# Moving a compression GEMM out of an attention loop and padding its queries to 128 rows

**Profile.** One profiled execution on the slowest core, in us unless ns is written; L12 is line 12 of the kernel. 1 busy time (PEld: TensorE's weight loads), 2 busy tenths in 40 slices (PEclk: granted clock), 3 DMA queues, 4 the chain that ended last, 5 costly groups with the idle time before them and its releaser, 6 DMA issues.

```text
span 2558.4 us, 31001 instructions
## 1 busy us (share of the span) xinstructions
PE 2403.7 (94%) x11349; PEld 1959.8 (77%) x11349; DVE 1538.6 (60%) x1962; ACT 1245.3 (49%) x1686; POOL 88.9 (3%) x177
## 2 busy tenths in 40 slices
PE   7888999999999999998899988899999979899998
PEld 6766888878888788896688777688777757688777
DVE  5655545555456655566555564656887644656886
ACT  5433444444434443444344443545776533546775
POOL 2200000000000000010000020000000110000000
PEclk9979999999999999998999989899999969899999
DMA  6410555415555455551155631556998310556996
GB/s 217 153 57 17 181 183 194 165 69 178 192 185 179 151 192 184 176 170 39 66 169 192 213 132 50 192 186 232 364 361 319 111 48 34 197 188 249 357 362 242
DMA packets 222112, 457.20 MB, mean 179 GB/s; under 512 B 16168, under 2 KB 122956, under 8 KB 221996
## 3 DMA queue, kind: packets, MB, share of 16 engines
q1 hardware_dynamic: 221484, 455.23, 50.9%
q0 software_dynamic: 448, 0.41, 0.1%
q10 hardware_dynamic: 64, 0.02, 0.0%
HBM read 454.55 MB, written 1.05 MB: 178 GB/s over the span
## 4 chain that ended last, share of the span: by engine, by line
PE 32%; DVE 8%; DMA 6%; ACT 5%; issue 1%; SPq 0%; POOL 0%; DVEq 0%; ACTq 0%
PE bank L845 7%; PE bank L847 6%; PE bank L846 6%; DVE tail L1822 5%; DMA raw<-in_moe_w_down_dram 3%; ACT head L1376 3%; PE bank L1311 2%; DMA side<-in_moe_w_up_dram 2%; PE bank L1313 2%; PE bank L1315 2%; PE bank L993 1%; PE bank L1011 1%; PE bank L929 1%; PE bank L933 1%; PE bank L931 1%
## 5 line engine op out<-in xcount | busy, mean ns | idle before, releaser
L1822 DVE TENSOR_TENSOR tail<-raw,head 128x2048 fp32r<-128x2048 f32 (+4 forms) x267 | 604.8, 2268 | 307.4 <-ACT head L1376 306.4
L1376 ACT ACTIVATE head<-raw 128x2048 fp32r<-128x2048 f32 (+4 forms) x267 | 501.0, 1877 | 239.0 <-PE bank L847 154.9
L845 PE MATMUL bank<-head,xh 128*128 128x512 f32 (+3 forms) x1512 | 591.7, 391 | 25.3 <-DVE xl L1891 13.1
L847 PE MATMUL bank<-head,xl 128*128 128x512 f32 (+3 forms) x1512 | 584.7, 387 | 0.0
L846 PE MATMUL bank<-tail,xh 128*128 128x512 f32 (+3 forms) x1512 | 584.0, 386 | 0.0
L1973 DVE TENSOR_TENSOR tail<-raw,head 128x2048 fp32r<-128x2048 f32 x120 | 275.1, 2292 | 196.7 <-ACT head L1503 196.7
L845 PEld LDWEIGHTS bank<-head,xh 128*128 128x128 f32 x1512 | 285.8, 189 | 83.7 <-issue 14.5
L847 PEld LDWEIGHTS bank<-head,xl 128*128 128x128 f32 x1512 | 285.4, 189 | 56.4
L846 PEld LDWEIGHTS bank<-tail,xh 128*128 128x128 f32 x1512 | 286.0, 189 | 53.5
L1503 ACT ACTIVATE head<-raw 128x2048 fp32r<-128x2048 f32 x120 | 229.9, 1916 | 100.8 <-PE bank L933 100.8
L845 PE MATMUL bank<-head,slot_xh 128*128 128x512 f32 x640 | 256.1, 400 | 2.5 <-DVE prob L2455 1.3
(11 more groups left out here) (361 smaller groups left out, 2800.7 us busy)
## 6 DMA issues: line engine op xcount, KB each, us to landing
raw<-in_moe_w_gate_dram SPq DMA_DIRECT2D x98, 512.0 KB, 4.8
raw<-in_moe_w_up_dram SPq DMA_DIRECT2D x98, 512.0 KB, 6.2
raw<-in_moe_w_down_dram SPq DMA_DIRECT2D x92, 512.0 KB, 5.3
raw<-in_ffn_w_gate_dram SPq DMA_DIRECT2D x88, 512.0 KB, 3.7
raw<-in_ffn_w_up_dram SPq DMA_DIRECT2D x88, 512.0 KB, 4.6
raw<-in_ffn_w_down_dram SPq DMA_DIRECT2D x88, 512.0 KB, 3.8
side<-in_moe_w_down_dram SPq DMA_DIRECT2D x36, 512.0 KB, 5.1
side<-in_moe_w_gate_dram SPq DMA_DIRECT2D x30, 512.0 KB, 4.8
```

Of the source, the lines that this page charges most:

```text
L845: nc.tensor.matmul(y, x0, cols(head), start=start, stop=False)
L847: return nc.tensor.matmul(y, x1, cols(head), start=False, stop=stop)
L1376: nc.scalar.activation(head[:, n % RING, 0:width], raw_at(n)[:, 0:width], ACT.Copy).then_inc(head_made, 1)
L1822: nc.vector.tensor_tensor(tail[:, s, 0:width], raw_at(n)[:, 0:width], head[:, s, 0:width].bitcast(F32), ALU.subtract).then_inc(tail_made, 1)
```

**Starting point.**

| | us |
|---|---|
| median of 3 runs | 2561.98 (2559.38 to 2564.37) |
| profiled execution | 2560.1 |
| its span, first to last instruction | 2558.4 |
| PE busy in the span | 2403.7 (94%) |
| DVE busy | 1538.6 (60%) |
| ACT busy | 1245.3 (49%) |
| POOL busy | 88.9 (3%) |
| mean granted TensorE clock | 0.964 |

**Computes.**

```python
q, k_c, v_c, k_s, v_s, k_w, v_w, gates = split(h @ w_in)      # 16 heads of 64, 4 groups
def compress(kv, pos, w1, w2):                                 # 15 blocks of 32 tokens
    blk = kv[:, cmp_idx] + pos
    return gelu(blk.reshape(..., 32 * 64) @ w1) @ w2
kc, vc = compress(k_c, ...), compress(v_c, ...)
p_cmp = masked_softmax(q @ kc.T, cmp_end <= t);  o_cmp = p_cmp @ vc
o_slc = causal attention of q over k_s, v_s     # 4 blocks, top 16: all of them are selected
o_win = causal attention of q over k_w, v_w     # the window of 512 holds all 256 tokens
o = (g0 * o_cmp + g1 * o_slc + g2 * o_win) @ w_out
```

**Change tried.**

- Queries are written into `z` in another column order (`qdst`), so that one transpose holds a head of an even group above and one of an odd group below. Each group of four query transposes is copied twice, into `qT` scaled by `parity[:, 0:1]` (1/8 on rows 0 to 63, zero below) and into `q_odd` scaled by `parity[:, 1:2]` (the reverse). Scores contract over all 128 rows, against keys of two groups. POOL's doubling of selected and window keys goes. MoBA's queries are treated the same way.
- `key_pairs` holds for each pair of groups 16 columns of compressed keys, then the 256 selected keys. A job of branch 1 has 16 more score columns, masked by `causal_cmp` (414 columns in place of 384). DVE copies them out of PSUM into `cs`, unit by unit, and the row maximum and exponentials read the rest. The separate compressed scores and their mask go.
- The transposed probabilities of every unit are copied by ACT, in all attention loops.
- The compression GEMM is now the stage `nsa_compress`, behind C, with its loads on SP and steps on ACT and DVE in the same place; `nsa_split` runs between the two pieces of C, gelu between the two of D (`nsa_gelu`), the hidden transposes behind E (`nsa_hidden`), keys and values between the two pieces of F (`nsa_keys_values`). Selected keys are turned behind D with the queries (4 transposes), window keys in iteration 4 of the loop (4 transposes).

```diff
+        q_odd = {"nsa": kT[:, 0:8, :], "moba": kT[:, 8:16, :]}
...
+        key_pairs = over_tile("key_pairs", [P, 2, NCMP + S], at_kT + 4 * 8 * S, F32)
...
+                qdst = lambda t, c, w: zdst(t, c, w).rearrange("p (r g d) -> p g r d", r=NSA_R, g=2)
...
-                    e["gemm_in"](w_in, 0, KD, [(0, 512)], zdst)
+                    e["gemm_in"](w_in, 0, KD, [(0, 512)], qdst)
                     if i == 0:
                         e["norm_memory_keys"]()
                     e["nsa_blocks"](j)
-                    e["gemm_in"](w_in, 0, KD, [(512, 512)], zdst)
+                    e["gemm_in"](w_in, 0, KD, [(512, 512)], qdst, between=lambda: e["nsa_split"](j))
                     if i == 0:
                         e["memory_keys"]()
-                    e["nsa_split"](j)
-                    e["gemm_in"](w_in, 0, KD, [(1536, 358)], zdst)
+                    e["nsa_compress"](j)
+                    e["gemm_in"](w_in, 0, KD, [(1536, 358)], zdst, between=lambda: e["nsa_gelu"](j))
                     e["nsa_queries"](j)
                     e["gemm_in"](w_in, 0, KD, [(1894, 358)], zdst)
-                    e["nsa_keys"](j)
-                    e["gemm_in"](w_in, 0, KD, [(2252, 356)], zdst)
+                    e["nsa_hidden"](j)
+                    e["gemm_in"](w_in, 0, KD, [(2252, 356)], zdst, between=lambda: e["nsa_keys_values"](j))
                     e["nsa"](j)
...
+        def key_spans(unit):
+
+            return [(lo + q["extra"], hi) for q, (lo, hi) in zip(unit, score_spans(unit))]
...
+                g = n // NSA_R
+                k, side_of = (n // 2, n % 2) if branch is None else (4 * (g // 2) + n % NSA_R, g % 2)
+                queries = (q_odd["moba" if branch is None else "nsa"] if side_of else qT)[:, k, :]
...
+                        keys = kT[:, k, 0:nk]
...
+                        keys = key_pairs[:, g // 2, 0:extra + nk] if branch == 1 else kT[:, 12 + g // 2, 0:nk]
...
+        def flips_of_queries(part, blocks):
+
+            return [([b for k in (2 * f, 2 * f + 1) for b in blocks(k)],
+                     ((qT[:, 2 * f:2 * f + 2, :], parity[:, 0:1]), (q_odd[part][:, 2 * f:2 * f + 2, :], parity[:, 1:2])), P, None)
+                    for f in range(4)]
...
-                            nc.tensor.matmul(s[:, 0:3 * P], identb[:, :], causal[:, :], start=True, stop=False)
-                        for t, (q, (lo, hi)) in enumerate(zip(unit, spans(unit))):
+                            nc.tensor.matmul(s[:, 0:score_spans(unit)[1][1]], identb[:, :], mask_of(unit), start=True, stop=False)
+                        for t, (q, (lo, hi)) in enumerate(zip(unit, score_spans(unit))):
...
+            def nsa_compress(j):
+                y = bank[7][:, :].rearrange("p (k n) -> p k n", k=2)
+                for s, v in c.readers[3]:
+                    pe.wait_ge(s, v)
+                pe.wait_ge(blocks_tail, j + 1)
+                for kind in range(2):
+                    for b in range(2):
+                        pe.wait_ge(tail_made, c.piece + 1)
+                        r = c.piece % RING
+                        for jj in range(8):
+                            q = 8 * b + jj
+                            ins = three(y[:, kind, :], blocks_h[:, q * P:(q + 1) * P], blocks_l[:, b, jj * P:(jj + 1) * P],
+                                        lambda x: x[:, r, jj * 256:(jj + 1) * 256], q == 0, q == 15)
+                        ins.then_inc(piece_used, 1)
+                        c.piece += 1
+                c.readers[3] = [(hidden_copied, j + 1)]
...
+                flips(flips_nsa()[1][0:4])
+                pe.wait_ge(act_z_read, c.act_z)
+                pe.wait_ge(dve_z_read, c.dve_z)
+                flips(flips_nsa()[1][4:5])
...
                 attend("nsa", heads_of_64(1) + heads_of_64(2),
-                       {1: block_piece(0, 0), 2: block_piece(0, 1), 3: block_piece(1, 0), 4: block_piece(1, 1),
-                        7: late_keys(0), 8: late_keys(1), 10: hidden, 12: keys_values, 14: late_keys_in, 15: scores,
+                       {1: chunks_read, 4: late_keys, 15: late_keys_in,
                         21: probsT(0), 23: probsT(1), 25: output(0), 26: output(1), 27: output(2), 28: output(3)})
...
-                    if 2 <= i < len(units) + 2 and u % 2 == 0:
+                    if 2 <= i < len(units) + 2:
                         w = spans(units[i - 2])[1][1]
                         act.wait_ge(probT_ready, u + 1)
                         wait(act, pv_ready, u - 1)
-                        nc.scalar.activation(probsT_of(u)[:, 0:w], bank[4][:, 0:w], ACT.Copy).then_inc(act_probT_copied, 1)
+                        nc.scalar.activation(probsT_of(u)[:, 0:w], bank[4 + u % 2][:, 0:w], ACT.Copy).then_inc(probT_copied, 1)
                 c.job += len(units)
...
+                        w = unit[0]["extra"] + unit[0]["nk"]
+                        if unit[0]["extra"]:
+                            count(nc.vector.tensor_copy(cs[:, :, unit[0]["head"], :], score_bank(part, u)[:, 0:2 * w]
+                                                        .rearrange("p (t x) -> p t x", t=T)[:, :, 0:NCMP]))
...
-                    u = c.job + i - 2
-                    if 2 <= i < len(units) + 2 and u % 2:
-                        w = spans(units[i - 2])[1][1]
-                        dve.wait_ge(probT_ready, u + 1)
-                        wait(dve, pv_ready, u - 1)
-                        nc.vector.tensor_copy(probsT_of(u)[:, 0:w], bank[5][:, 0:w]).then_inc(dve_probT_copied, 1)
```

More of the change, by code:

```diff
@@ L612, in plan_moe, with plan_in @@
             raw_slot.extend(n % (RING + 1) for n in range(3 * N_EXPERT))
-        def plan_in(w, k0, K, chunks, dst, gelu=False, back=1, defer=False):
+        def plan_in(w, k0, K, chunks, dst, gelu=False, back=1, defer=False, between=None):
             kp = min(K, 4)
@@ L657, in load, with gemm_in @@
                     sp.dma_start(dst, src).then_inc(piece_loaded[raw_slot[n]], 16)
-            def gemm_in(w, k0, K, chunks, dst, gelu=False, back=1, defer=False):
+            def gemm_in(w, k0, K, chunks, dst, gelu=False, back=1, defer=False, between=None):
                 kp = min(K, 4)
@@ L877, in gemm_in @@
                         chunk_piece(k0, K, k, width)
+                        if between and not k:
+                            between()
                     c.chunk_read(gelu)
@@ L1040, in nsa @@
                 pe.wait_ge(dve_z_read, dve_n)
-                def block_piece(kind, b):
-                    def run():
-                        if not kind and not b:
-                            pe.wait_ge(act_z_read, c.act_z)
-                            pe.wait_ge(dve_z_read, c.dve_z)
-                        pe.wait_ge(tail_made, c.piece + 1)
-                        pe.wait_ge(blocks_tail, j + 1)
-                        s = c.piece % RING
-                        for jj in range(8):
-                            q = 8 * b + jj
-                            ins = three(bank[(3, 7)[kind]][:, 0:256], blocks_h[:, q * P:(q + 1) * P],
-                                        blocks_l[:, b, jj * P:(jj + 1) * P],
-                                        lambda r: r[:, s, jj * 256:(jj + 1) * 256], q == 0, q == 15)
-                        ins.then_inc(piece_used, 1)
-                        c.piece += 1
-                    return run
@@ L1097, in scores @@
-                def scores():
-                    pe.wait_ge(cmp_kv_copied, j + 1)
-                    for t in range(T):
-                        for n in range(8):
-                            ins = nc.tensor.matmul(bank[3][:, t * 256 + n * 32:t * 256 + (n + 1) * 32],
-                                                   qT[:, n, t * P:(t + 1) * P],
-                                                   kcT[:, n // 2, :, :].rearrange("p r c -> p (r c)"), start=True, stop=True)
-                    ins.then_inc(cmp_scores, 1)
+                pe.wait_ge(cmp_kv_copied, j + 1)
@@ L1459, in chunk_out, with gemm_in @@
                     r = T * norm + t
-                    nc.scalar.activation(dst(t, c0, width), bank[pair + t][:, 0:width], ACT.Gelu if gelu else ACT.Copy,
-                                         scale=rstd[:, r:r + 1]).then_inc(act_z_read, 1)
+                    y = dst(t, c0, width)
+                    nc.scalar.activation(y, as_dst(bank[pair + t][:, 0:width], y), ACT.Gelu if gelu else ACT.Copy, scale=rstd[:, r:r + 1]).then_inc(act_z_read, 1)
                 c.chunk_read(gelu)
-            def gemm_in(w, k0, K, chunks, dst, gelu=False, back=1, defer=False):
+            def gemm_in(w, k0, K, chunks, dst, gelu=False, back=1, defer=False, between=None):
                 kp = min(K, 4)
```

307 lines of the change are left out of this document (152 added, 155 removed).

**Estimate beforehand.** TensorE was taken to set the time over the whole span; 2558.4 + 15.8 + 14.5 (projections) − 35.9 − 42.9 (NSA loops) − 4.7 (MoBA) − 1.0 (MLA) = 2504.2 us span, 2508 as a median, range 2490 to 2532.

**Effect.** The kernel now needs 2.3% less time.

The changed kernel takes 2504.14 us (median of four runs, 2498.88 to 2509.14), the kernel before 2563.18 in the same comparison: a ratio of 0.977, interval 0.9746 to 0.9795. Run a second time (`after_again`) it took 2507.27, ratio 0.9768 (0.9753 to 0.9784). The profiled execution took 2498.88 us, its span is 2497.1, against 2560.1 and 2558.4 before: 61.3 us of span.

A forecast was written before the change was run, and what follows sets the result against it.

The forecast's parts named there:

- the step on the clock: NSA loops: some clock falls stay, 12 us at 1.2 GHz in each layer, costing half, 6 us.
- Padding: Attention scores over 128 rows: the stop on either side goes, PE's MoBA unit falls from 2.16 to 1.80 us.
- The four terms of the unit: MoBA unit on PE: mask 0.16, scores 0.65, three transposes 0.32, probabilities by values 0.67; sum 1.80 us.
- The ACT chain: MoBA and window units: maximum, exponentials and ACT's copy in series set two periods of 3.70 us, 1.85 a unit.
- MoBA's gain: MoBA loop: 13 steady units by 0.31 us and two or three early ones, 4.7 us less.
- The loop: 83: Each NSA loop: 76.8 us at the high clock plus 6 for cold time, 83, against 118.9 and 125.9 before.
- the full-clock sum: Each NSA loop at the high clock: fill, units, outputs, late keys, softmax and drain add to 76.8 us.
- the fill: Start of each NSA loop, up to unit 4 with no GEMM beside it: 6.5 us.
- the rival "no cold stretch": NSA loops: clock stays up as in MoBA, 6.5 us less a layer, 2494.5 us in all; chance 0.15.
- The projections: Projection stretches with the moved GEMM and wait: 41.6 us (+14.5) in the first NSA layer, 42.0 (+15.8) in the second.
- the starving rival: Moved GEMM: head and tail run serially, 1.5 us more in each of eight pieces, 2519 us; chance 0.14.
- MLA: −1 forecast: MLA loop: two iterations lose a DVE copy, about 0.49 us each, ahead of the output PE waits for; −1 us.

The follow-up runs named there:

- copy_first: Changed kernel with ACT's copy of the probabilities of unit i-2 placed ahead of its exponentials of unit i, in all attention loops; 2502.44 us.
- rows64: Changed kernel with padding alone undone: MoBA and NSA scores contract again over the 64 rows of the head; 2524.29 us.
- copies_in_turn: Changed kernel with transposed probabilities copied by ACT for even and DVE for odd units, as in the kernel before; 2506.12 us.
- halves: Changed kernel with the tail of the blocks made in two halves, the first compression pieces each waiting for their half alone; 2502.47 us.
- before_gemm_moved: Kernel before with only the compression GEMM, block split and hidden-layer copy moved out of the loop; 2538.53 us, ratio 0.9913.

**Why the prediction was right.**

The time was 2504.14 against 2508, inside the forecast's own 2500 to 2515. Part of that is luck: the step on the clock failed, and its error is made up by others. The steps, one by one:

**Padding: right in mechanism, and nearly in size.** The four terms of the unit (0.16, 0.65, 0.32, 0.67) all stand in the rows above, and `copy_first` shows the sum of 1.80, as 1.81, once nothing waits. The Trainium skill's TensorEngine Tiling (Array Packing), Key Properties, says that a change of tiling mode drains the engine; `rows64` agrees, and gives the price here: 2.16 less 1.81, 0.35 us a unit for going to 64 rows and back; with ACT's chain at 1.93 only 0.23 of it shows. The Trainium skill's TensorE: Matmul & The Clock Gate (Why this matters for your kernels) says that a single matmul with K of 32 takes the same time as one with K of 128. Between 128-row matmuls it took more: the same scores go from 0.65 to 0.85 us.

**The ACT chain: right in place, low by 0.08 a unit.** I worked out that the values can start at S+2.22, S being the end of the scores, where the next transposes start. The rows have S at 514.19 and the values at 516.45, S+2.26; within that DVE's maximum starts 0.20 behind S in place of 0.10, and the values 0.05 behind the copy's end in place of 0.10. Most of what was missed comes after: the values take 0.78 to the next mask, in place of 0.67, when they had to wait. Two units so take 3.85, not 3.70. MoBA's gain was forecast as 4.7 and is 3.3 for this and for one early unit that waits for a copy (2.61 us). With the compressed scores in it a pair takes 4.02, against the 3.92 forecast. (The mask of such a unit has 416 columns in the trace, 16 more for each of its two jobs, and not the 414 of the section on the change.)

**The loop: 83 right for a wrong reason.** The loops took 80.6 and 80.3. I had 76.8 at the full clock and 6 for cold stretches. The cold came to nothing, and the full-clock sum was 3.8 and 3.5 too low. In the second loop, forecast and measured: up to unit 5 with the late keys 6.9 and 10.3; units 5 to 15 21.6 and 22.4; 16 to 24 with softmax 20.2 and 19.3; 25 2.8 and 3.3; 26 to 28 12.9 and 13.2; 29 to 31 5.6 and 5.7; drain 6.8 and 6.1. So one step failed in size, the fill, and DVE's queue ahead of its first maximum shows why:

```profile
1118.16 2.29 DVE L1845 TENSOR_TENSOR tail<-raw,head 128x2048 fp32r<-128x2048 f32 x1 [4.64 <-ACT head L1394]
1120.37 0.58 DVE L1938 TENSOR_SCALAR z<-bank,rstd 128x356 f32<-128x356 f32 x1
1120.87 0.18 DVE L2047 COPY side<-bank 128x32 f32<-128x32 f32 x1
1120.96 0.61 DVE L2051 TENSOR_REDUCE negmax<-bank 128x1 f32<-128x128 f32 x2
```

A weight tail and the output of chunk F come before the first maximum. The first scores end at 1119.00, so it starts about 1.8 us later than they allow, and PE's third mask waits 1.01 us for the same output of chunk F. I had counted the exponentials of the fill, not what was queued ahead of them. Before, PE had GEMM pieces to do at that place. The compressed-score copy, bounded by 0.1 and 0.4 and taken as 0.17, is the 0.18 above.

**The clock: the step that failed.** I kept 12 us cold in each loop since the fill and the output iterations have PE idle much as before. They do (1.0 us, 0.9, three times 1.47), and the clock stayed up all the same. The low stretches of before stood behind the longer waits that the GEMM's tails made (3.71 and 2.66 us), behind the late keys' wait of 2.30 in the first loop and behind the tiny score matmuls, all gone from the loop, and behind two of the three waits of 1.47 in each loop. Those waits are still there, and with 128-row scores none of them has such a stretch behind it. So the rival "no cold stretch" was right about the loops, at a chance of 0.15. Its 2494.5 (2496 with the 6 us a layer that the sum had for cold) was missed by the fill, the projections and MoBA, which came out longer.

**The projections: mechanism right, 0.8 and 1.9 us short.** The wait for `blocks_l` in the second layer was forecast as 2.2 and is 1.99, in the first layer 0.9 and 1.18, and all four pieces then came without a stall: the starving rival is out. Missed in the second layer: the clock fell behind that wait and made the GEMM 1.5 us longer. A wait on PE has a second price.

**MLA: −1 forecast, −8.7 in the profile.** Whether the copies gave their 1 us can't be read from these rows. What the term left out is that the same instructions have two lengths, 11 us apart, at two clocks. Less these 7.7 us the span would have been 2504.8, where the sum said 2504.2. That agreement rests on errors that cancel: the loops were 5.1 us better than forecast, the projections, MoBA and the rest 5.7 worse.

**What to carry to other kernels.**

Contract over all 128 rows where a short matmul stands between full ones, even at the price of zeros: two changes of rows cost 0.35 us here, a fifth of a unit. A GEMM that stands beside an attention loop is not free work, even where its own pieces never wait: its heads and tails stand in the queues of ACT and DVE, and a short step of the loop waits behind them. Between projection chunks, where no such step stands behind them, it ran without a gap once its inputs were there. Before placing a wait, read what stands behind it in the same queue, and ahead of it too: the fill and the failed MoBA loop both cost more by their queue than by their own length. And weigh a wait by the clock too: the same 1.47 us was harmless in one kernel and was followed by 3.4 us at 1.2 GHz in another.

**What the runs showed of the hardware that was not expected.**

- A wait of PE of 1.97 to 1.99 us ahead of dense matmuls was followed by 3.4 us at 1.2 GHz in five profiles of six, one of 0.92 or 0.93 us in none of three.
- Three waits of 1.47 us, 4.4 to 6.2 us from one to the next, stand ahead of the outputs in each NSA loop. With 128-row scores none was followed by a low stretch (five profiles: both of the changed kernel, `copies_in_turn`, `copy_first` and `halves`). With 64-row scores one of three was, in each loop of `rows64`, and two of three in each loop of `before` and `before_gemm_moved`.
- Identical MLA instructions took 47.5 us at a mean clock of 0.89 (`after_again`) and 58.8 at 0.65 (`rows64`).
- In MoBA six values matmuls take 0.78 us to the next start when they waited for their input (516.45 to 517.23), and 0.67 when they did not (518.37 to 519.04).
